# Fourteen first loads ahead of the core-number branch, one tensor shared by the stages, and no barriers around the branches, in an eight-core encoder layer

## The chip, the cores and the metric

The kernel is one program for the 8 cores of one Trainium2 chip. Each core runs the same program and branches on its core number to the code of its role. The metric is the device time of the slowest core, in microseconds (us). Before the change the median of 3 runs is 1620.03 us (1619.64 to 1624.62).

## What is computed

```python
u = rms_norm(h, mix_norm_gain)
aq, ak, av, dqkv, dgate, da, db = jnp.split(u @ w_in, SPLITS, axis=-1)
o_att = rms_norm(chunked_rel_attention(aq, ak, av, ...), att_out_gain)      # own chunk of 64 + 8 before it
dq, dk, dv = jnp.split(causal_short_conv(dqkv, dn_conv_w), 3, axis=-1)      # 4 taps, then SiLU
o_dn = rms_norm(gated_delta_rule(dq, dk, dv, log_decay, beta), dn_out_gain) * silu(dgate)
h = h + concatenate([o_att, o_dn]) @ w_out
h = h + square(relu(rms_norm(h, ffn_norm_gain) @ w_ff1)) @ w_ff2
```

x is 2 x 8192 x 1024 in float32, the feed-forward width is 4096, and there are 8 attention heads of 64 and 4 delta heads of 128. The delta rule runs over the whole sequence, so a core that owns a late part of it must first carry the state through all that comes before.

## The kernel before, in words

Each batch element belongs to four cores (0 to 3, 4 to 7). Core j owns 10, 9, 7 or 6 blocks of 256 rows and runs all blocks ahead of them as well, for the state alone. `role(npre, nown)` writes the code of one role, so the program holds it four times, and each core jumps to its own copy.

A role has three stages. The **deep** stage (functions `pe_deep`, `act_deep`, `dve_deep`, `pool_deep`, `sp_deep`) normalises x, projects it, convolves and runs the delta rule. The **attention** stage (`pe_att` and so on) projects q, k and v again for the owned rows, does the band attention, adds the residual and writes h, while it loads and converts the feed-forward weights. The **feed-forward** stage (`pe_ffn` and so on) does both large products. The order of instructions on each engine is written out by hand, by half steps `hs` and quarter steps `a = 4 * hs + st`; all data is moved by the queue of SyncE (SP). Each stage is a `Block`, which ends in a barrier of all engines, and a stage that owns semaphores ends in a further barrier, a clearing of them, and a barrier.

Ahead of the roles stands a constants stage (L111 to L143). SP loads `cst` (identity, ones, triangle, block mask, two masks), `small` (gains and other columns) and the first four tiles of x (`x_tok`, L119); VectorE (DVE), ScalarE (ACT) and GpSimd (POOL) make a few constants from them. A barrier ends it. Then each engine loads the core number from memory (L1890), branches on `who < 2` and again on the core itself, with a barrier of all engines after each branch (L1892 to L1909). Roles 0 fall through both branches, roles 1 and 2 jump once, roles 3 jump twice. At the end roles 0, 1 and 2 jump over the code behind them.

The start of the deep stage is this. ACT squares the four tiles with a row sum (`square_x`, L682). POOL makes the scale of each row from the sums (L1034 to L1038), TensorE (PE) spreads it over the partitions (`row_scale`, L514), ACT copies it to `rbc` (L696), and DVE multiplies the transposed x with it into `uA` (`first_u`, L865). Meanwhile SP has loaded the transposed x (`x_fm` and `xTq`, L1188 and L1167) and four pieces of `w_in` (`first_weight`, L1185), and, as soon as a tile of `x_tok` is squared, the next tile into its place (L1195). On ACT the order is: four squares, `rbc`, piece 0 of the weights (L689), the square of the fifth tile, pieces 1 to 3. The first projection of PE (`project`, L579) waits for `uA` and all four pieces.

Of the kernel before, what the change touches and what calls it, by code (L numbers as in the profile page):

```python
# [7 lines left out]
F32 = mybir.dt.float32  # L8
BF16 = mybir.dt.bfloat16
# [3 lines left out]
D = 1024  # L13
# [11 lines left out]
def build_program():  # L25
# [24 lines left out]
    with root:  # L50
# [17 lines left out]
        ident_f = SB(root, "ident_f", [128, 128])  # L68
        ones_f = SB(root, "ones_f", [128, 128])
# [41 lines left out]
        with ExitStack() as st:  # L111
            cst_f = SB(st, "cst_f", [128, 6, 128])
            s_cst, s_sml, s_nexp = sems(st, "cst sml nexp")
            with nc.Block() as block:
                def sp_const(e):
                    e.dma_start(out=cst_f[:], in_=cst).then_inc(s_cst, 16)
                    e.dma_start(out=smallt[:], in_=small).then_inc(s_sml, 16)
                    for i in range(4):
                        e.dma_start(out=x_tok[i], in_=xs[i * 128:(i + 1) * 128, :]).then_inc(s_xtok[i], 16)  # L119

                def dve_const(e):
                    e.wait_ge(s_cst, 16)
                    e.wait_ge(s_sml, 16)
                    e.tensor_copy(out=ident_f[:], in_=cst_f[:, 0, :])
                    e.tensor_copy(out=ones_f[:], in_=cst_f[:, 1, :])
                    e.tensor_scalar(out=qg8, in0=qg, scalar1=0.125, scalar2=None, op0=ALU.mult)
                    e.wait_ge(s_nexp, 1)
                    e.tensor_scalar(out=nexpA, in0=nexpA, scalar1=-1.0, scalar2=None, op0=ALU.mult)

                def act_const(e):  # L130
                    e.wait_ge(s_sml, 16)
                    e.activation(out=nexpA, in_=alog, func=AF.Exp).then_inc(s_nexp, 1)

                def pool_const(e):
                    e.wait_ge(s_cst, 16)
                    e.tensor_copy(out=ident_bf[:], in_=cst_f[:, 0, :])
                    e.tensor_copy(out=ones_bf[:], in_=cst_f[:, 1, :])
                    e.tensor_copy(out=blk_bf[:], in_=cst_f[:, 3, :])

                block.sync(sp_const)  # L140
                block.vector(dve_const)
                block.scalar(act_const)
                block.gpsimd(pool_const)  # L143

        def role(npre, nown):
# [8 lines left out]
            with ExitStack() as s1:  # L154
# [8 lines left out]
                tri_f = SB(s1, "tri_f", [128, 128])  # L163
# [24 lines left out]
                xTq = [SB(s1, f"xTq{i}", [128, 2, 512]) for i in range(2)]  # L188
# [10 lines left out]
                cqT = [SB(s1, f"cqT{i}", [128, 4, 512], BF16) for i in range(3)]  # L199
                sqk = SB(s1, "sqk", [128, 8, 512], BF16)  # L200
# [34 lines left out]
                stg = [cqT[i][:].rearrange("p h n -> p (h n)").bitcast(F32) for i in range(3)]  # L235
                stg.append(sqk[:, 0:4, :].rearrange("p h n -> p (h n)").bitcast(F32))
                s_wl = sems(s1, "wl0 wl1 wl2 wl3")
                s_wk, s_wc, s_ml, s_abl, s_mk, s_ms, s_dgw = sems(s1, "wk wc ml abl mk ms dgw")
                s_xt = sems(s1, "xt")[0]
                s_xq = pair(s1, "xq")  # L240
# [106 lines left out]
                def pe_deep(e):  # L347
# [183 lines left out]
                    def decays(s):  # L531
                        b7_free(("de", s))
                        e.wait_ge(s_gs, (7 if s >= SPRE else 5) + gs0(s))
                        e.matmul(b7[:, 0:16], lhsT=tri_f[:], rhs=gg4[:, 0, 0:16], start=True, stop=True)
                        e.matmul(b7[:, 16:32], lhsT=ones_f[:], rhs=gg4[:, 0, 0:16], start=True, stop=True)
                        g_ = flat(gg4[:])
                        e.matmul(b7[:, 128:256], lhsT=g_, rhs=tri_f[:], start=True, stop=False)
                        e.matmul(b7[:, 128:256], lhsT=flat(uu[:, 0, :, :]), rhs=ident_f[:], start=False, stop=True)
                        e.matmul(b7[:, 256:384], lhsT=g_, rhs=ntri_f[:], start=True, stop=False)
                        m = e.matmul(b7[:, 256:384], lhsT=flat(uu[:, 1, :, :]), rhs=ident_f[:], start=False, stop=True)  # L540
                        if s >= SPRE:
                            e.matmul(b7[:, 384:512], lhsT=g_, rhs=tri_f[:], start=True, stop=False)
                            m = e.matmul(b7[:, 384:512], lhsT=flat(uu[:, 2, :, :]), rhs=ident_f[:], start=False, stop=True)
# [617 lines left out]
                def sp_deep(e):  # L1161
# [29 lines left out]
                    for i in range(4):  # L1191
                        first_weight(i)
# [807 lines left out]
```

## Time and profile before

| what | us |
|---|---|
| median of 3 runs | 1620.03 |
| the profiled execution, its own time | 1624.52 |
| its span, on the slowest core (core 1) | 1623.1 |
| spans of cores 0 to 3 | 1505.5, 1623.1, 1606.8, 1619.8 |
| spans of cores 4 to 7 | 1513.8, 1611.9, 1612.7, 1621.5 |
| PE busy on core 1 | 1410.0 (87%) |

The span runs from the first to the last instruction of a core. The own time of an execution is slightly longer than the span of its slowest core, here by 1.4 us. Cores 1 and 5 have the same role, as have 2 and 6, 3 and 7, 0 and 4. Busy time of an engine counts neither branches nor waits nor the issuing of DMAs; in the rows these stand under the engine's name with a q (SPq, ACTq, PEldq).

### The profile page before, as it was taken

Reading aid. Unit: us, or ns where it says so; the run is one execution under the profiler, and the core shown is the slowest. Engines: PE = TensorE matmul, PEld = TensorE weight load, DVE = VectorE, ACT = ScalarE, POOL = GpSimd, SP = SyncE. Lnnn points to the kernel's source line nnn. Section 1 sums busy time; section 2 is a strip of 40 time slices with the busy share of each in tenths; the row PEclk is TensorE's granted clock in tenths of the full one; section 3 lists DMA queues with packets and bytes.
Section 4 is the critical chain, followed back from the end, with each engine's and each line's share of the span. In section 5 each row is a group of like instructions: output and inputs, shape, how many; then the busy total and the mean of one; then the engine's idle time right before and its main releaser. Section 6 shows DMA issues by size and latency. Waiting matters only on the chain. (4 is left out here: it accounts for less than half of the span.)

```text
span 1623.1 us, 40586 instructions; the slowest of 8 cores (1505.5 to 1623.1 us)
## 1 busy us (share of the span) xinstructions
PE 1410.0 (87%) x14576; PEld 849.8 (52%) x14576; DVE 613.9 (38%) x1151; ACT 762.1 (47%) x1521; POOL 694.3 (43%) x967
## 2 busy tenths in 40 slices
PE   0589999999999999649888888738999999999997
PEld 0245555555555655523444444317775676577563
DVE  1337666565667777753333333432001000100100
ACT  2445666655666566655546455505422342233210
POOL 2654666465565644348334321104542342244230
PEclk9998999999999999759999999968999999999999
DMA  7733332232221101236343544474022012012101
GB/s 213 232 106 108 103 119 82 78 106 58 88 67 54 55 27 55 79 92 189 122 144 104 180 128 162 143 252 165 26 79 74 19 66 78 19 61 79 53 14 67
DMA packets 51858, 160.21 MB, mean 99 GB/s; under 512 B 5824, under 2 KB 6080, under 8 KB 50112
## 3 DMA queue, kind: packets, MB, share of 16 engines
q1 hardware_dynamic: 51648, 157.46, 30.0%
q8 instruction: 126, 2.06, 0.5%
q14 instruction: 84, 0.69, 0.1%
HBM read 132.27 MB, written 25.17 MB: 97 GB/s over the span
## 5 line engine op out<-in xcount | busy, mean ns | idle before, releaser
L1841 POOL TENSOR_TENSOR aT<-rz 128x256 bf16<-128x256 f32 x288 | 177.5, 618 | 310.0 <-ACT rz L1787 309.5
L579 PE MATMUL ps<-uA,WW 128*128 128x512 bf16 x800 | 199.8, 388 | 19.7 <-ACT WW L689 19.7
L1787 ACT ACTIVATE rz<-ps 128x256 f32<-128x256 f32 x288 | 110.5, 385 | 183.2 <-PE ps L1728 177.6
L1728 PE MATMUL ps<-nT,W1a 128*128 128x256 bf16 x1728 | 191.9, 274 | 1.3 <-ACT nT L1775 1.3
L1728 PEld LDWEIGHTS ps<-nT,W1a 128*128 128x128 bf16 x1728 | 169.7, 98 | 23.5 <-issue 1.7
L579 PEld LDWEIGHTS ps<-uA,WW 128*128 128x128 bf16 x800 | 78.3, 100 | 112.4 <-issue 29.7
L1494 ACT ACTIVATE PT<-ps 128x512 bf16<-128x512 f32 x160 | 86.6, 594 | 86.5 <-PE ps L1407 86.5
L593 PE MATMUL ps<-prw,dgw 128*128 128x512 bf16 x400 | 107.4, 392 | 13.3 <-ACT prw L739 12.3
L1832 DVE TENSOR_TENSOR hr<-ps,hr 128x512 f32<-128x512 f32 x36 | 24.9, 692 | 226.3 <-PE ps L1743 226.3
L748 ACT ACTIVATE thb<-ps 128x512 f32<-128x512 f32 x118 | 70.3, 596 | 81.5 <-PE ps L593 81.4
L1378 PE MATMUL ps<-uA,WW 128*128 128x512 bf16 x352 | 86.5, 391 | 23.6 <-PEq L154 7.9
L633 ACT ACTIVATE ABt<-ps 128x1024 bf16<-128x1024 f32 x76 | 77.6, 1021 | 48.8 <-PE ps L389 37.5
L1804 DVE TENSOR_SCALAR nb<-hn,fss 128x1024 bf16<-128x1024 f32 x9 | 6.8, 753 | 237.1 <-ACT fss L1765 237.1
L739 ACT ACTIVATE prw<-ps 128x512 bf16<-128x512 f32 x100 | 59.7, 597 | 70.0 <-PE ps L579 68.3
L1447 PE MATMUL ps<-Wout,catT 128*128 128x512 bf16 x288 | 70.7, 390 | 21.6 <-DVE akT L1542 10.0
L1050 POOL TENSOR_TENSOR uA<-xTq,rbc 128x1024 bf16<-128x1024 f32 x36 | 84.8, 2355 | 0.0
L1743 PE MATMUL ps<-catdn,aT 128*128 128x512 bf16 x324 | 75.8, 379 | 0.0
L784 DVE TENSOR_TENSOR XY<-ps,XY 128x512 bf16<-128x512 f32 x95 | 65.3, 688 | 23.9 <-PE ps L417 22.9
L1743 PE MATMUL ps<-WW,aT 128*128 128x512 bf16 x288 | 73.9, 379 | 0.0
L1610 POOL TENSOR_SCALAR W1a<-stgA,smallt 128x1024 bf16<-128x1024 f32 x24 | 68.0, 2845 | 0.6 <-DMA stgA<-w_ff 0.6
L1743 PE MATMUL ps<-uA,aT 128*128 128x512 bf16 x288 | 68.0, 379 | 0.0
L1775 ACT ACTIVATE nT<-ps 128x1024 bf16<-128x1024 bf16 x9 | 9.2, 1024 | 120.0 <-PE ps L1714 120.0
(259 smaller groups left out, 2990.8 us busy)
## 6 DMA issues: line engine op xcount, KB each, us to landing
stgA<-w_ff SPq DMA_DIRECT2D x55, 512.0 KB, 5.0
xTq<-xsT SPq DMA_DIRECT2D x38, 512.0 KB, 4.1
xtok<-xs SPq DMA_DIRECT2D x32, 512.0 KB, 3.8
xres<-xs SPq DMA_DIRECT2D x18, 512.0 KB, 4.8
out<-xres SPq DMA_DIRECT2D x18, 512.0 KB, 5.5
hn<-out SPq DMA_DIRECT2D x18, 512.0 KB, 5.1
hr<-out SPq DMA_DIRECT2D x18, 512.0 KB, 4.1
out<-hr SPq DMA_DIRECT2D x18, 512.0 KB, 2.7
```

Of the source, the lines that this page charges most:

```text
L579: m = e.matmul(bank[:, 0:512], lhsT=Wc(kt, c0, c0 + 128), rhs=U[:, kt, :], start=(kt == 0), stop=(kt == 7))
L593: m = e.matmul(ps[q % 2][:, 0:512], lhsT=dgw[:, p, j, :], rhs=prw[:, p, j:j + 512], start=(j == 0), stop=(j == 3))
L633: e.activation(out=ABt[l % 2][:].rearrange("p i a h c -> p (i a h c)"), in_=ps23[:, 0:1024], func=AF.Copy).then_inc(s_AB, 1)
L748: e.activation(out=thb[NSI[q] % 2][:], in_=ps[q % 2][:, 0:512], func=AF.Tanh, scale=0.5).then_inc(s_th, 1)
L1050: e.tensor_tensor(out=uT[s % 2][:, 2 * i:2 * i + 2, :], in0=x_, in1=rbc[:].unsqueeze(1).to_broadcast([128, 2, 512]), op=ALU.mult).then_inc ...
L1378: x_ = e.matmul(bank[:, 0:512], lhsT=WinA[:, kt, c0:c0 + 128], rhs=U[:, kt, :], start=(kt == 0), stop=(kt == 7))
L1447: x_ = e.matmul(ps[4 + a_ % 3][:, 0:512], lhsT=catT[i % 2][:, kt * 128:(kt + 1) * 128], rhs=Wout[:, kt, half * 512:(half + 1) * 512], star ...
L1494: e.activation(out=flat(PT[par][n % 2][:]), in_=ps[par][:, 0:512], func=AF.Exp, bias=(hmask if kb < 4 else 0.0)).then_inc(s_xp[par], 1)
L1728: m = e.matmul(ps[z % 4][:, 0:SBT], lhsT=W1c(kt, ft), rhs=nT[ob % 2][:, kt, :], start=(kt == 0), stop=(kt == 7))
L1743: m = e.matmul(ps[4 + half][:, 0:512], lhsT=aT[ob % 2][:, ft, tt * 128:(tt + 1) * 128], rhs=W2p[ft][:, half * 512:(half + 1) * 512], start ...
L1787: e.activation(out=rz[z % 2][:], in_=ps[z % 4][:, 0:SBT], func=AF.Relu).then_inc(s_rz, 1)
L1841: e.tensor_tensor(out=aT[ob % 2][:, ft, :], in0=rz[z % 2][:], in1=rz[z % 2][:], op=ALU.mult).then_inc(s_aT, 1)
```

## The change: what it does

- One tensor `arena` of 128 x 15872 bfloat16, allocated for the whole program, takes the place of several tensors of each stage. In the deep stage it holds the staging of weights, `cqT`, `sqk`, `xTq` and the constants `cst_f`; in the attention stage `stgA`, `xres`, `catT`, `nrm`, `sq`, `cat`; in the feed-forward stage `fstg`, `hn`, `hr`, `nb`, `rz`.
- The constants stage is gone. `first_loads` issues on SP, ahead of the branch: `cst`, `small`, four tiles of `x_tok`, two of `x_fm`, two of `xTq` and the four weight pieces. The other engines go to the core number at once. `ident_f`, `ones_f` and `tri_f` are read in place in `arena`. What the engines did in the constants stage now stands at the start of each role.
- The two small loads of masks and triangle in the deep stage (L1196, L1197) are gone.
- The barriers after the branches and at the end of the branches are gone, and so are the feed-forward stage's `Block` with its barrier and the clearing of its semaphores with its two. SP waits for the last two stores after the branches have joined.

```diff
+        arena = SB(root, "arena", [128, 15872], BF16)
...
+        cst_f = view(14336, 1536, F32).rearrange("p (a n) -> p a n", a=6)
+        cqT = [view(2048 * i, 2048).rearrange("p (h n) -> p h n", h=4) for i in range(3)]
+        sqk = view(6144, 4096).rearrange("p (h n) -> p h n", h=8)
+        xTq = [view(10240 + 2048 * i, 2048, F32).rearrange("p (a n) -> p a n", a=2) for i in range(2)]
+        stgK = [view(2048 * i, 2048, F32) for i in range(4)]
...
-            with nc.Block() as block:
-                def sp_const(e):
-                    e.dma_start(out=cst_f[:], in_=cst).then_inc(s_cst, 16)
...
+        def first_loads(e):
+            e.dma_start(out=cst_f, in_=cst).then_inc(s_cst, 16)
+            e.dma_start(out=smallt[:], in_=small).then_inc(s_sml, 16)
+            for i in range(4):
+                e.dma_start(out=x_tok[i], in_=xs[i * 128:(i + 1) * 128, :]).then_inc(s_xtok[i], 16)
+            for i in range(2):
+                e.dma_start(out=x_fm[i], in_=xsT[256 * i:256 * i + 256, 0:512].rearrange("(a p) n -> p a n", p=128)).then_inc(s_xfm[i], 16)
+            for i in range(2):
+                e.dma_start(out=xTq[i], in_=xsT[512 + 256 * i:768 + 256 * i, 0:512].rearrange("(a p) n -> p a n", p=128)).then_inc(s_xq[i], 16)
+            for i in range(4):
+                e.dma_start(out=stgK[i].rearrange("p (a n) -> p a n", a=2), in_=w_in[256 * i:256 * i + 256, 2048:2560].rearrange("(a p) n -> p a n", p=128)).then_inc(s_kl[i], 16)
+
+        first_loads(nc.sync)
...
+                    e.wait_ge(s_sml, 16)
+                    e.activation(out=nexpA, in_=alog, func=AF.Exp).then_inc(s_nexp, 1)
                     for hs in HALVES:
...
                     clear_columns()
+                    e.wait_ge(s_cst, 16)
+                    e.tensor_copy(out=ident_bf[:], in_=ident_f)
+                    e.tensor_copy(out=ones_bf[:], in_=ones_f)
+                    e.tensor_copy(out=blk_bf[:], in_=cst_f[:, 3, :]).then_inc(s_cc, 1)
...
-                    for i in range(2):
-                        e.dma_start(out=x_fm[i], in_=xsT[256 * i:256 * i + 256, 0:512].rearrange("(a p) n -> p a n", p=128)).then_inc(s_xfm[i], 16)
-                    load_part(2)
-                    load_part(3)
-                    for i in range(4):
-                        first_weight(i)
+
                     for i in range(4):
                         e.wait_ge(s_sx, i + 1)
                         e.dma_start(out=x_tok[i], in_=xs[512 + i * 128:640 + i * 128, :]).then_inc(s_xtok[i], 16)
-                    e.dma_start(out=Odn[:, 0:2, :], in_=cst[:, 4:6, :]).then_inc(s_ml, 16)
-                    e.dma_start(out=tri_f[:], in_=cst[:, 2, :]).then_inc(s_ml, 16)
...
-                with nc.Block() as block:
-                    block.tensor(pe_ffn)
...
+                pe_ffn(nc.tensor)
...
         who = nc.partition_id() % 4
         with nc.If(who < 2):
-            nc.all_engine_barrier()
             with nc.If(who == 0):
-                nc.all_engine_barrier()
                 role(*ROLES[0])
             with nc.Else():
-                nc.all_engine_barrier()
                 role(*ROLES[1])
-            nc.all_engine_barrier()
...
+        for tt in range(TT):
+            nc.sync.wait_ge(s_last[tt], 16)
```

SP's queue, from the core number to the first loads of role 0's deep stage. Before (the four loads of `x_tok`, L119, stand just ahead of these rows):

```order
L1890 TENSOR_LOAD partition_id_ptr [waits barrier_Pool_Activation_PE_DVE_SP_release]
L1890 TENSOR_LOAD partition_id
L1900 REGISTER_ALU
L1900 COMPARE_AND_BRANCH
L1896 REGISTER_ALU [waits barrier_Pool_Activation_PE_DVE_SP_release]
L1896 COMPARE_AND_BRANCH
L1241 UNCONDITIONAL_BRANCH [waits barrier_Pool_Activation_PE_DVE_SP_release]
L1188 DMA WW<-xsT 128x2x512 x2
L1167 DMA xTq_1<-xsT 128x2x512 x2
L1185 DMA cqT_1<-w_in 128x2x512 x3
L1185 DMA sqk<-w_in 128x2x512
L1195 DMA WW<-xs 128x1024 [waits s_sx_1] x4
```

With the change:

```order
L127 DMA WW<-xs 128x1024 x4
L129 DMA WW<-xsT 128x2x512 x2
L131 DMA arena<-xsT 128x2x512 x2
L133 DMA arena<-w_in 128x2x512 x4
L1874 TENSOR_LOAD partition_id_ptr
L1874 TENSOR_LOAD partition_id
L1880 REGISTER_ALU
L1880 COMPARE_AND_BRANCH
L1878 REGISTER_ALU
L1878 COMPARE_AND_BRANCH
L1230 UNCONDITIONAL_BRANCH
L1186 DMA WW<-xs 128x1024 [waits s_sx_1] x4
```

The eight loads of transposed x and weights now stand ahead of the two loads of the core number and the branches; the reload of `x_tok` stands first behind them, and no barrier lies between.

ACT's queue over the same stretch. Before:

```order
L132 ACTIVATE smallt<-smallt 128x4 [waits s_sml_0]
L114 UNCONDITIONAL_BRANCH
L1890 TENSOR_LOAD partition_id_ptr [waits barrier_Pool_Activation_PE_DVE_SP_release]
L1890 TENSOR_LOAD partition_id
L1900 REGISTER_ALU
L1900 COMPARE_AND_BRANCH
L1896 REGISTER_ALU [waits barrier_Pool_Activation_PE_DVE_SP_release]
L1896 COMPARE_AND_BRANCH
L1238 UNCONDITIONAL_BRANCH [waits barrier_Pool_Activation_PE_DVE_SP_release]
L682 ACTIVATE WW,xss<-WW 128x1024 [waits s_xtok0_0]
L682 ACTIVATE WW,xss<-WW 128x1024 [waits s_xtok1_0]
```

With the change:

```order
L1874 TENSOR_LOAD partition_id_ptr [waits barrier_Pool_Activation_PE_DVE_SP_release]
L1874 TENSOR_LOAD partition_id
L1880 REGISTER_ALU
L1880 COMPARE_AND_BRANCH
L1878 REGISTER_ALU
L1878 COMPARE_AND_BRANCH
L1227 UNCONDITIONAL_BRANCH
L736 ACTIVATE smallt<-smallt 128x4 [waits s_sml_0]
L667 ACTIVATE WW,xss<-WW 128x1024 [waits s_xtok0_0]
L667 ACTIVATE WW,xss<-WW 128x1024 [waits s_xtok1_0]
```

The small exponential moved from ahead of the branches to behind them; the core number is now the first thing that ACT does.

## Rows read from the trace of the kernel before

**Rows 1.** Cores: span and mean granted TensorE clock
```profile
core 1: 1623.1 us, clock 0.959
...
core 5: 1611.9 us, clock 0.963
...
core 7: 1621.5 us, clock 0.958
```

**Rows 2.** Chain that ended last, core 1: start us, us, what
```profile
1090.96 3.59 DMA hn<-out
...
1558.94 55.27 PE ps L1743 x256
```

**Rows 3.** Waits in the first 48 us of core 1: total us, times, longest
```profile
PE ps L579 <- ACT WW L689: 19.7, 1, 19.7
...
ACT WW L682 <- DMA WW<-xs: 5.6, 1, 5.6
```

**Rows 4.** Timeline, core 7: start us, us, instruction, [idle before, releaser]
```profile
1.97 1.94 SPq L119 DMA_DIRECT2D WW<-xs  x4
...
4.54 0.29 POOL L136 CAST ident_bf<-cst_f 128x128 bf16<-128x128 f32 x1 [3.85 <-DMA cst_f<-cst]
...
5.96 0.21 ACT L132 ACTIVATE smallt<-smallt 128x4 f32<-128x4 f32 x1
...
20.65 1.28 ACT L682 ACT_TABLE_LOAD   x1 [14.48 <-PEq L1906]
...
24.51 0.16 POOL L1107 MEMSET ex<- 128x80 f32 x1 [3.30 <-issue]
...
31.83 0.60 ACT L696 ACTIVATE rbc<-ps 128x512 f32<-128x512 f32 x1 [5.62 <-PE ps L514]
32.53 2.36 DVE L865 TENSOR_TENSOR uA<-WW,rbc 128x1024 bf16<-128x1024 f32 x2 [26.09 <-ACT rbc L696]
...
43.32 1.06 ACT L682 ACTIVATE WW<-WW 128x1024 f32<-128x1024 f32 x1 [5.66 <-DMA WW<-xs]
...
48.28 2.29 PE L579 MATMUL ps<-uA,WW 128*128 128x512 bf16 x5 [16.55 <-ACT WW L689]
```

**Rows 5.** Windows, core 1: us, busy by engine, PEclk, DMA share, GB/s
```profile
8.00:10.00 2.00, 0.00 (x0) 0.00 (x0) 0.00 (x0) 0.00 (x0) 0.00 (x0) 1.00 0.99 324
...
14.00:16.00 2.00, 0.00 (x0) 0.00 (x0) 0.00 (x0) 0.00 (x0) 0.00 (x0) 1.00 0.03 8
...
20.00:22.00 2.00, 0.00 (x0) 0.00 (x0) 0.00 (x0) 2.00 (x5) 0.04 (x1) 1.00 0.63 204
...
30.00:32.00 2.00, 0.00 (x0) 0.00 (x0) 1.89 (x2) 0.00 (x0) 0.00 (x0) 1.00 1.01 333
```

**Rows 6.** Lines L1890, L1896 and L1897, core 1: ns min/median/max, start us
```profile
L1890 SPq TENSOR_LOAD <-partition_id_ptr x1: 2222/2222/2222, 7.2 to 7.2; - x1
...
L1890 SPq TENSOR_LOAD <-partition_id x1: 1843/1843/1843, 9.4 to 9.4; - x1
...
L1896 PEldq COMPARE_BRANCH  x1: 4340/4340/4340, 12.1 to 12.1; - x1
...
L1897 ACTq DRAIN  x1: 45/45/45, 15.5 to 15.5; - x1
```

**Rows 7.** DMA issues of the page: KB each, us from issue to landing
```profile
xtok<-xs SPq DMA_DIRECT2D x32, 512.0 KB, 3.8
```

**Rows 8.** Line L579, first and last start: core 1, then core 5
```profile
L579 PE MATMUL ps<-uA,WW x800: 377/379/634, 47.2 to 624.6; 128*128 128x512 bf16 x160
...
L579 PE MATMUL ps<-uA,WW x800: 377/379/634, 44.1 to 614.6; 128*128 128x512 bf16 x160
```

**Rows 9.** Lines L1879 and L1900 of core 1, then L1879 of core 7
```profile
L1879 SPq EVENT_SEMAPHORE  x2: 17/17/17, 1615.5 to 1617.7; - x2
...
L1900 PEldq COMPARE_BRANCH  x2: 92/2150/4208, 11.5 to 1618.9; - x2
...
L1879 SPq EVENT_SEMAPHORE  x2: 17/17/17, 1618.1 to 1620.4; - x2
```

More of the change, by code:

```diff
@@ L78, in build_program @@
         s_xfm = sems(root, "xfm0 xfm1")
+        s_xq = pair(root, "xq")
+        s_kl = sems(root, "wl0 wl1 wl2 wl3")
+        s_cst, s_sml = sems(root, "cst sml")
+        s_last = pair(root, "last")
+        F_SEMS = sems(root, "Fwl0 Fwl1 Fwc Fnl0 Fnl1 Fhl0 Fhl1 Frs FnA FnD Fpn FnTd FnTa Fpz Frz FaT Fpo Fob")
         ps01 = [root.enter_context(nc.psum_tensor(f"ps{i}", [128, 512], F32)) for i in range(2)]
@@ L233, in role @@
                 orc = SB(s1, "orc", [128, 4])
[L235 to L238, printed above, removed]
+                stg = stgK
+                s_wk, s_wc, s_abl, s_mk, s_ms, s_dgw, s_nexp, s_cc = sems(s1, "wk wc abl mk ms dgw nexp cc")
                 s_xt = sems(s1, "xt")[0]
-                s_xq = pair(s1, "xq")
                 s_us = sems(s1, "us")[0]
@@ L959, in masks @@
                                         in1=mg.unsqueeze(2).to_broadcast([128, 8, 8]), op=ALU.mult).then_inc(s_mk, 1)
+                    e.wait_ge(s_sml, 16)
+                    e.tensor_scalar(out=qg8, in0=qg, scalar1=0.125, scalar2=None, op0=ALU.mult)
+                    e.wait_ge(s_nexp, 1)
+                    e.tensor_scalar(out=nexpA, in0=nexpA, scalar1=-1.0, scalar2=None, op0=ALU.mult)
                     for hs in HALVES:
@@ L1274, in role @@
                 orc = SB(s1, "orcA", [128, 1])
-                cat = SB(s1, "catA", [128, 512], BF16)
-                catT = [SB(s1, f"catT{i}", [128, D], BF16) for i in range(2)]
-                xres = [SB(s1, f"xres{i}", [128, D]) for i in range(2)]
+                cat = view(15360, 512)
+                catT = [view(10240 + 1024 * i, 1024) for i in range(2)]
+                xres = [view(6144 + 2048 * i, 2048, F32) for i in range(2)]
                 s_wl = sems(s1, "Awl0 Awl1 Awl2")
@@ L1874, in sp_ffn @@
                             e.wait_ge(s_ob, 4 * ob + 2 * tt + 2)
-                            e.dma_start(out=out_d[row0:row0 + 128, :], in_=hr[tt][:]).then_inc(s_ost[tt], 16)
+                            e.dma_start(out=out_d[row0:row0 + 128, :], in_=hr[tt]).then_inc(s_ost[tt] if ob + 1 < nown else s_last[tt], 16)
                         if ob + 1 < nown:
                             load_res(ob + 1)
-                    for tt in range(TT):
-                        e.wait_ge(s_ost[tt], 16 * nown)
-                with nc.Block() as block:
-                    block.tensor(pe_ffn)
-                    block.scalar(act_ffn)
-                    block.vector(dve_ffn)
-                    block.gpsimd(pool_ffn)
-                    block.sync(sp_ffn)
+                pe_ffn(nc.tensor)
+                act_ffn(nc.scalar)
+                dve_ffn(nc.vector)
+                pool_ffn(nc.gpsimd)
+                sp_ffn(nc.sync)
             s13.close()
```

162 lines of the change are left out of this document (64 added, 98 removed).

## The prediction

> **What bounds the kernel now.** I read the spans of the cores first [rows 1]. Cores 1 and 7 end within 1.6 us of each other, so a gain counts only as far as both roles have it. The chain that ended last says what the end hangs on [rows 2]. It runs from the first load of the feed-forward stage at 1091 us to TensorE's last products at 1614.2, and the span ends 9 us later, with one addition and one store between. In the stages' middle the change moves no instruction. So the change can act at the head and at the tail, and I read both.
>
> At the head TensorE does almost nothing for 47 to 48 us. The waits of core 1 name the cause in two steps [rows 3]. Its first projection waits 19.7 us for ScalarE's weight conversion, and ScalarE waited before that 5.6 us for the reloaded x tile. On core 7, which jumps twice, the deep stage begins at 20.6 us, the fifth square at 43.32 and the projection at 48.28 [rows 4]. From the fifth square to the projection it is 4.96 us of unbroken ScalarE work (one square, six conversions), so **the landing of the fifth x tile sets the start**. That tile is the ninth large load behind the branch. The windows of core 1 show the loss [rows 5]: 324 GB/s while the first tiles land, 8 GB/s while the engines branch, and 333 GB/s again only at 30 us. The head is bound by bytes that are asked for late.
>
> **The change, part by part.**
>
> *Bytes.* The 14 loads are 12 of 0.524 MB, 0.39 MB and 0.05 MB, 6.7 MB in all. By 12 us the present kernel has moved 2.5 MB (the four tiles and the two small tensors). The other 4.2 MB would follow without a gap. At 324 to 333 GB/s [rows 5] they take 13 us, so the burst ends near 25 us, and the fifth tile (1.6 us more, and about 1 us of landing) is there at 28. At 204 GB/s, the slowest filled window of the head [rows 5], 4.2 MB take 20.6 us and the tile is there at 37.
>
> *SP's own path to that tile.* SP issues 14 loads at 0.48 us each (four in 1.94 us, the first two ahead of them from about 1.0 [rows 4]), done at 8 us, or at 11 if its queue backs up. The core number takes 2.2 + 1.8 us [rows 6]. A jump costs 4.3 us on TensorE and 3.5 on ScalarE (from about 12.0, beside TensorE's 12.1, to 15.5 [rows 6]). Core 7 pays two: 8 to 11, plus 4.1, plus 7 to 8.7, plus 0.3, is 19.4 to 24.1 us. A load lands 3.8 us after issue on a short queue [rows 7]: 23 to 28. Bytes and path nearly tie; I take 29 for core 7, one above the later, and 28 for core 1 with its one jump.
>
> *ScalarE and the rest.* ScalarE starts the core number at about 1.1 us, where SP starts its loads, instead of 7.2 [rows 6], and meets no barrier. On core 7 it is in the role at 1.1 + 4.1 + 0.2 + 2 x 4.0 = 13.4 instead of 20.65 [rows 4]. Table load (1.3), the small exponential (0.2, the only addition here) and four squares (1.05 each) take 5.7, and `rbc` starts 5.6 later, its wait for TensorE [rows 4]: 24.7. It ends at 25.3, and piece 0 (two conversions, 1.3 by the six above) is done at 26.6. That is ahead of the tile at 29, so these costs are covered; if the cover goes they count in full. GpSimd's three casts (0.3 us each [rows 4]) lie under the squares. VectorE's four products into `uA` take 4.7 us after `rbc` (two in 2.36 [rows 4]), to 30.1, under the conversions. The masks and triangle come with `cst`. Two small loads less count nothing; they stood behind the tile. The later reloads and pieces 4 to 6 keep their order and waits, and move with the start.
>
> *Head.* First projection at 29 + 5.0 = 34.0 on core 7 instead of 48.3: **14.3 us**. On core 1 28 + 5.0 = 33.0 instead of 47.2: 14.2. Bounds: 9 less, if the burst goes at 204 GB/s, and 2 more, if SP and bytes both come at their early end.
>
> *Does a shift carry to the end?* Cores 1 and 5 have one role. They start 3.1 us apart and end the projections 10.0 apart [rows 8]; the further 7 go with the granted clock, 0.959 against 0.963 [rows 1]. A late start is not made up. I take the carry as whole; the lower bound is none.
>
> *Tail.* On core 7 the last store has landed at 1620.4 [rows 9] and the span ends at 1621.5: three barriers and a clearing, 1.1 us, go. Core 1 jumps at its end. TensorE's jump starts at 1618.9 and takes 4.2 us to 1623.1 [rows 9]. Now TensorE may jump at 1614.2, under SP's work. SP jumps when it has issued the last store, at 1615.5 instead of 1618.9 [rows 9], and waits for the landing behind the jump: **3.4 us**, between 1.1 (the barriers alone) and 4.7 (a jump wholly hidden).
>
> A rule bears on the jumps. The Trainium skill, Runtime: NRT & Kernel Launch, Instruction fetch mechanics, says that a taken branch out of the two pages that the engine holds must fetch its target before it goes on. The trace agrees, with 4.3 us [rows 6].
>
> *Sum.* Core 7: 1621.5 - 14.3 - 1.1 = 1606.1. Core 1: 1623.1 - 14.2 - 3.4 = 1605.5. The slowest span falls by 17.0, and the profiled execution's own 1624.5 to 1607.5. It stands 4.5 above the median of 1620.0. In this execution core 1 led by clock, as core 5 beside it shows; a median one should have the roles closer, and so gain what core 7 gains, 15.4. **Forecast 1605 us.**
>
> **The rivals.**
>
> *Fetches slowed by the burst.* The code of the role is now fetched while the DMA engines are full; before, it was fetched at 8 GB/s [rows 5]. The nearest price of one more fetch is GpSimd's 3.3 us with nothing to wait for, just after the branch [rows 4]. Two jumps that each cost 3.3 more put core 7's tile at 28 + 6.6 = 35, the projection at 40 and the gain at 8.3 + 1.1: 1611. For it: the shares of DMA in the burst are near 1. Against: no fetch under full load ends on the path here to be read. Chance 0.17.
>
> *Fetches behind the burst.* If a jump waits until all data ahead of it has moved, ScalarE and SP of core 7 get out of the second jump at 25 + 4.3 = 29.3. From there it is 5.7 + 5.6 + 0.6 + 1.3 + 5.0 = 18.2 us to the projection, 47.5: gain 0.8 + 1.1, 1618, no change. If the burst also goes at 204 GB/s, ending at 32.6, the second jump ends at 36.9, the projection starts at 55.1 and the time is 1620 + 6.8 - 1.1 = 1626, slower. The point that decides is the end of the second jump: from 31.2 us on (48.3 + 1.1 - 18.2) the kernel loses, from 36.1 by over 0.3%. For it: one set of DMA engines serves both. Against: data and code have queues of their own in the page. The Trainium skill, DMA: Bandwidth & Descriptors, Queues, rings and completion order, says that a DMA engine takes turns between queues packet by packet; by that a fetch waits for a packet or two, the first rival and not this one. Chances: 0.07 with no change, 0.03 slower.
>
> *The head as forecast, but not the carry.* The clock or waits in the deep stage take back most of it, leaving under 4.9 us. For it stand the 7 us between equal roles [rows 8]. 0.03.
>
> **How the numbers follow.** The forecast has 0.70. The three times shown spread over 5 us from run to run. Downwards the head's bound of 2, the tail's of 1.3 and half that spread give 1599. Upwards the first rival with half the spread reaches 1613, and the slow bound of the head (9, a time of 1614) lies just past it. The range 1599 to 1613 so leaves out the two later rivals and the far ends, under 2 in 10. A measurement of this kernel can tell 0.3%, 4.9 us, from no change. Faster by more: 0.88 (forecast, first rival, and all but a little of their spread). Within: 0.09. Slower: 0.03.
>
> **What would show it.** After the change the windows from 2 to 26 us should show 260 to 330 GB/s without a gap. ScalarE's first square should start near 11 us on core 1 and 15 on core 7, SP's reload at 19 to 24, the fifth square at 28 to 29, the projection at 33 to 34, all later stages earlier by the same 14 us, and SP's last wait should be the last instruction. A second jump past 31 us, a window under 200 GB/s before 20 us, or a start that is early and projections that do not end earlier would prove me wrong.

## The result and the profile after

The changed kernel's median is 1614.86 us, beside 1623.65 us for the kernel before in the same measurement (11 runs each). The ratio is 0.9951, with a 95% interval of 0.994 to 0.9963: faster by about 8 us. The forecast was 15, with a time of 1605 and a range up to 1613. Medians are over all runs, ratios only over those in which neither half of the chip (cores 0 to 3, 4 to 7) ran slower at a lower clock, 8 of the changed kernel's 11, and in the traced execution of six_ahead below it was cores 0 to 3 that did. The profiled execution has an own time of 1615.92 us, and these are the cores that answer to [rows 1], with core 3, now the slowest, added:

```profile
core 1: 1593.7 us, clock 0.966
...
core 3: 1614.8 us, clock 0.952
...
core 5: 1601.0 us, clock 0.963
...
core 7: 1610.7 us, clock 0.960
```

The medians of cores 1 and 5 fell from 1615.8 and 1616.1 (21 runs of the kernel before) to 1604.0 and 1604.2, those of cores 3 and 7 from 1619.3 and 1619.2 to 1610.9 and 1608.7. Before, the two roles were 3 us apart; now cores 3 and 7, which jump twice, are 5 to 7 us behind cores 1 and 5 by these medians, though in three of eight runs another core was the slowest.

The head of core 7 answers to [rows 4] (timeline: start us, us, instruction, idle time before it and what ended it):

```profile
6.53 7.65 SPq L133 DMA_DIRECT2D arena<-w_in  x4
...
17.45 0.29 POOL L1120 CAST ident_bf<-arena 128x128 bf16<-128x128 f32 x1 [0.20 <-POOL mhalf L1099]
...
18.00 1.28 ACT L736 ACT_TABLE_LOAD   x1 [18.00 <-issue]
...
19.41 1.04 ACT L667 ACTIVATE WW<-WW 128x1024 f32<-128x1024 f32 x1
...
25.73 1.06 ACT L667 ACTIVATE WW<-WW 128x1024 f32<-128x1024 f32 x1 [5.18 <-issue]
...
31.16 2.56 SPq L1186 DMA_DIRECT2D WW<-xs  x4
...
33.96 0.60 ACT L681 ACTIVATE rbc<-ps 128x512 f32<-128x512 f32 x1 [5.00 <-PE ps L499]
...
36.09 1.06 ACT L667 ACTIVATE WW<-WW 128x1024 f32<-128x1024 f32 x1 [0.32 <-DMA WW<-xs]
...
41.06 1.44 PE L564 MATMUL ps<-uA,WW 128*128 128x512 bf16 x3 [7.20 <-ACT WW L674]
```

The first projection starts at 41.06 instead of 48.28: a gain of 7.2 us where 14.3 was forecast. The reader is to see three things. ScalarE enters the role at 18.0, not at 13.4. It then stands still for 5.18 us between the first and the second square on "issue", that is, for nothing that the profile shows as a releaser, no load and no engine. And SP's reload goes out at 31.16, not at 19 to 24. The fifth square waits only 0.32 us for its tile: **two late paths end together**, ScalarE's own and SP's. Before, the same square waited 5.66 us for its tile [rows 4]. Core 3, the slowest, shows the same pair, both some 2 us later:

```profile
33.31 1.98 SPq L1186 DMA_DIRECT2D WW<-xs  x4
...
37.89 1.06 ACT L667 ACTIVATE WW<-WW 128x1024 f32<-128x1024 f32 x1
```

Its tile landed at 37.75, and ScalarE was free for it at 37.8.

The lines of the core number and the branches on core 7 answer to [rows 6] (ns min/median/max, then first and last start in us):

```profile
L1874 SPq TENSOR_LOAD <-partition_id_ptr x1: 1000/1000/1000, 14.2 to 14.2; - x1
...
L1880 ACTq COMPARE_BRANCH  x1: 45/45/45, 3.2 to 3.2; - x1
...
L1880 PEldq COMPARE_BRANCH  x1: 6860/6860/6860, 4.5 to 4.5; - x1
...
L1880 SPq COMPARE_BRANCH  x1: 45/45/45, 16.4 to 16.4; - x1
...
L1883 ACTq COMPARE_BRANCH  x1: 45/45/45, 9.7 to 9.7; - x1
...
L1883 PEldq COMPARE_BRANCH  x1: 7297/7297/7297, 11.6 to 11.6; - x1
...
L1883 SPq COMPARE_BRANCH  x1: 45/45/45, 25.8 to 25.8; - x1
```

Only TensorE's rows carry the jump in the branch's duration. On the other engines it is read from one branch to the next instruction. TensorE's jumps cost 6.9 and 7.3 us, where the same jumps took 3.8 and 3.6 on this core before and 4.3 on core 1 [rows 6]. ScalarE pays 6.5 (3.2 to 9.7) and 8.3 (9.7 to 18.0), SP 9.5 (16.4 to 25.8) and 5.3 (25.8 to 31.16). On core 3 it is otherwise: SP's two jumps took 4.2 and 3.8 us there (25.2 to 33.3), as the burst was then thinning out, and it was late because its 14 issues ended at 17.9 and the core number took another 7.2.

The windows of core 7 answer to [rows 5] (us, busy by engine, PEclk, DMA share, GB/s):

```profile
4.00:6.00 2.00, 0.00 (x0) 0.00 (x0) 0.00 (x0) 0.00 (x0) 0.00 (x0) 1.00 1.00 325
...
16.00:18.00 2.00, 0.00 (x0) 0.00 (x0) 0.00 (x0) 0.00 (x0) 1.33 (x8) 1.00 0.99 237
...
22.00:24.00 2.00, 0.00 (x0) 0.00 (x0) 0.00 (x0) 0.00 (x0) 0.00 (x0) 1.00 0.76 255
24.00:26.00 2.00, 0.00 (x0) 0.00 (x0) 0.00 (x0) 0.28 (x1) 0.00 (x0) 1.00 0.52 155
26.00:28.00 2.00, 0.00 (x0) 0.00 (x0) 0.00 (x0) 2.00 (x5) 0.00 (x0) 1.00 0.38 147
28.00:30.00 2.00, 0.00 (x0) 0.00 (x0) 0.00 (x0) 0.95 (x2) 0.72 (x2) 1.00 0.17 51
30.00:32.00 2.00, 0.18 (x1) 0.21 (x2) 0.00 (x0) 0.00 (x0) 1.53 (x2) 1.00 0.01 4
```

From 2 to 24 us there is no gap, and the mean is 283 GB/s (11 windows from 195 to 341). Then the burst thins out: the DMA share falls to 0.52, 0.38 and 0.17, and the last of the 14 loads has landed at 30.8 us, not at 25. At 30 to 32 us the DMA engines stand idle again, as at 14 to 16 before [rows 5], because SP is still in its second jump.

The end answers to [rows 9]: SP's last two waits (L1886), of core 1 and then of core 7.

```profile
L1886 SPq EVENT_SEMAPHORE  x2: 17/17/17, 1593.6 to 1593.6; - x2
...
L1886 SPq EVENT_SEMAPHORE  x2: 17/17/17, 1608.4 to 1610.7; - x2
```

On core 1 TensorE's last product ends 5.0 us before the end of the span, where it was 8.95 before. On core 7 it is 3.55 instead of 4.65. The store's landing is hidden under SP's jump on core 1, and is the last thing on core 7.

### The profile page after: what moved, and what is told of

Read it like the earlier page. It is cut to its first block and busy times, and to the rows that moved or that the text cites. A ratio compares the mean times of both kernels' runs of the same rounds, so it can differ in the third digit from the quotient of the medians.

```text
span 1614.8 us, 47200 instructions; the slowest of 8 cores (1503.5 to 1614.8 us)
## 1 busy us (share of the span) xinstructions
PE 1404.8 (87%) x17288; PEld 853.8 (53%) x17288; DVE 743.8 (46%) x1435; ACT 823.5 (51%) x1521; POOL 815.7 (51%) x1094
## 5 line engine op out<-in xcount | busy, mean ns | idle before, releaser
L1828 POOL TENSOR_TENSOR aT<-arena 128x256 bf16<-128x256 f32 x192 | 117.9, 617 | 197.0 <-ACT arena L1774 196.6
L564 PEld LDWEIGHTS ps<-uA,WW 128*128 128x128 bf16 x1120 | 106.5, 99 | 122.6 <-issue 16.4
L1041 POOL TENSOR_TENSOR uA<-arena,rbc 128x1024 bf16<-128x1024 f32 x60 | 141.1, 2352 | 2.8 <-DMA arena<-xsT 2.5
L1774 ACT ACTIVATE arena<-ps 128x256 f32<-128x256 f32 x192 | 73.2, 383 | 118.4 <-PE ps L1715 110.4
L1715 PE MATMUL ps<-nT,W1a 128*128 128x256 bf16 x1152 | 128.8, 275 | 1.3 <-ACT nT L1762 1.3
L1715 PEld LDWEIGHTS ps<-nT,W1a 128*128 128x128 bf16 x1152 | 113.4, 99 | 16.6 <-issue 1.7
L771 DVE TENSOR_TENSOR XY<-ps,XY 128x512 bf16<-128x512 f32 x160 | 109.8, 686 | 26.6 <-PE ps L402 25.2
L991 POOL TENSOR_TENSOR KV<-KV,sc 128x512 bf16<-128x512 bf16 x64 | 66.5, 1039 | 82.1 <-DVE KV L791 82.1
L1092 POOL TENSOR_TENSOR arena<-ckT 128x512 bf16<-128x512 bf16 x64 | 67.1, 1049 | 50.9 <-DVE ckT L919 50.9
L401 PEld LDWEIGHTS ps<-XY,ABt 64*64 64x64 bf16 x1280 | 53.3, 110 | 73.9 <-issue 73.4
L811 DVE SCALAR_TENSOR_TENSOR Rb<-ps,sc,KV 128x128 bf16<-128x128 f32 x256 | 72.0, 344 | 20.5 <-PE ps L335 19.9
L401 PE MATMUL ps<-XY,ABt 64*64 64x64 bf16 x1280 | 70.8, 197 | 10.3 <-DVE XY L771 10.3
```

Source lines behind the costliest of these rows:

```text
L401: e.matmul(ps[4][LO, c_:c_ + 64], lhsT=Q[LO, i, 0 if st == 5 else 1, h, :], rhs=X[LO, j, :], start=True, stop=True)
L564: m = e.matmul(bank[:, 0:512], lhsT=Wc(kt, c0, c0 + 128), rhs=U[:, kt, :], start=(kt == 0), stop=(kt == 7))
L771: e.tensor_tensor(out=flat(X[:]), in0=ps[4][:, 0:512], in1=flat(X[:]), op=ALU.add).then_inc(s_XY, 1)
L1041: e.tensor_tensor(out=uT[s % 2][:, 2 * i:2 * i + 2, :], in0=x_, in1=rbc[:].unsqueeze(1).to_broadcast([128, 2, 512]), op=ALU.mult).then_inc ...
L1715: m = e.matmul(ps[z % 4][:, 0:SBT], lhsT=W1c(kt, ft), rhs=nT[ob % 2][:, kt, :], start=(kt == 0), stop=(kt == 7))
L1828: e.tensor_tensor(out=aT[ob % 2][:, ft, :], in0=rz[z % 2], in1=rz[z % 2], op=ALU.mult).then_inc(s_aT, 1)
```

## The experiments

Three readings of the missing 7 us were set against each other. A: the jumps fetch code while the DMA engines are full, and cost twice as much. B: the burst's bytes set the start. C: SP's path does (slow issues, a core number read under load, then its jumps). "First projection" is that of TensorE in the profiled execution. Each ratio is to the kernel before, measured beside it. One execution is a rough measure of a start: with the head's code unchanged, core 1's first projection stands at 47.3 us in the kernel before and at 43.5 in tail_only; those of cores 3 and 7 differ by up to 1.5.

| kernel | median us | ratio, 95% interval | first projection, core 1 / 3 / 7 |
|---|---|---|---|
| before | 1623.65 | | 47.3 / 48.4 / 48.3 |
| changed | 1614.86 | 0.9951, 0.994 to 0.9963 | 37.0 / 42.9 / 41.1 |
| late_first | 1613.65 | 0.9938, 0.9916 to 0.996 | 37.0 / 38.0 / 37.8 |
| tail_only | 1621.17 | 0.9988, 0.9971 to 1.0006 | 43.5 / 46.9 / 48.5 |
| no_burst | 1621.59 | 0.9991, 0.9979 to 1.0004 | 42.3 / 51.8 / 51.6 |
| six_ahead | 1619.23 | 0.9968, 0.9954 to 0.9982 | 41.6 / 45.0 / 47.0 |
| head_barriers | 1621.97 | 0.999, 0.997 to 1.0009 | 44.5 / 49.5 / 50.0 |
| id_first | 1613.18 | 0.9938, 0.9917 to 0.9959 | 39.0 / 41.8 / 39.2 |
| fifth_ahead | 1614.39 | 0.9947, 0.9926 to 0.9968 | 34.8 / 45.4 / 44.6 |
| fifth_ahead_mid | 1607.15 | 0.991, 0.989 to 0.993 | 33.4 / 34.0 / 31.0 |
| mid_only | 1610.56 | 0.9931, 0.9915 to 0.9947 | 37.5 / 37.4 / 38.0 |

### The same loads, without a burst under the jumps (no_burst)

```diff
-        first_loads(nc.sync)
...
+                    first_loads(e)
                     for i in range(4):
                         e.wait_ge(s_sx, i + 1)
                         e.dma_start(out=x_tok[i], in_=xs[512 + i * 128:640 + i * 128, :]).then_inc(s_xtok[i], 16)
```

> The changed kernel with its 14 first loads issued behind the branch, in the role: no load is under way during the jumps. Theory A: each jump falls back to 3.5 to 4.3 us (6.6 to 8.3 with the loads ahead); SP of core 7 reaches the role at about 13 us, 14 loads then take 20 to 28 us, the first projection comes at 40 to 45. The time 1611 to 1617. Theory B (bytes): the jumps stay as long as with the loads ahead, and the first projection comes 11 us later than in the changed kernel, at 52, time 1624. Theory C: SP's 14 issues, with the same short queue, still take 12 us in all, but behind the jumps.

TensorE's two jumps on core 7 (the two lines of the branches, ns, then start in us):

```profile
L1880 PEldq COMPARE_BRANCH  x1: 3734/3734/3734, 2.9 to 2.9; - x1
...
L1883 PEldq COMPARE_BRANCH  x1: 5013/5013/5013, 6.8 to 6.8; - x1
```

The jumps fall back to 3.7 and 5.0 us; with the loads under way they took 6.9 and 7.3, with the same code and the same branches. This is what A expected of them (3.5 to 4.3), and B did not. SP's own pair, which is the one on the path, gains less: 4.1 and 6.2 us (2.5 to 6.6 and 6.7 to 12.85) against 9.5 and 5.3. The start is where B put it (51.6 for 52), and later than A's 40 to 45; the time of 1621.59 misses A's 1611 to 1617 and lies nearer B's 1624. SP is in the role at 12.85, as expected, but its first load takes 4.36 us to issue and lands 8.2 us after it was begun, the 14 issues take 17 us (C had 12), and the loads need until 45.2.

```profile
12.85 4.36 SPq L124 DMA_DIRECT2D arena<-cst  x1
```

So the order "jump fast, then ask" is worth no more than the kernel before with its shorter end. The early loads pay for themselves even at the price of slow jumps.

How a fetch is held up shows in the trace itself. ScalarE and GpSimd of core 7 branch at 3.19 us. These are the DMA queues in the changed kernel from 3.2 to 7.6 us (packets, MB, share of 16 engines), and then from 7.6 to 8.0:

```profile
DMA packets 534, 1.40 MB, mean 317 GB/s; under 512 B 182, under 2 KB 182, under 8 KB 534
## 3 DMA queue, kind: packets, MB, share of 16 engines
q1 hardware_dynamic: 534, 1.40, 101.7%
```
```profile
q1 hardware_dynamic: 37, 0.13, 106.9%
q14 instruction: 2, 0.02, 22.6%
```

In no_burst the same branches are at 2.53, and from 3.4 to 4.0 us there is this:

```profile
q14 instruction: 4, 0.03, 19.1%
q8 instruction: 1, 0.02, 13.2%
```

The first packet of code starts 4.6 us after the branch under load and 1.0 us without. The packet itself is short in both (0.6 and 0.5 us), so the wait lies ahead of the packet. ScalarE's stall between the squares (20.55 to 25.73 us) reads alike: no packet of code starts from 16.9 to 22.4 us, and five do in the stall. The queues from 20.5 to 25.7 us:

```profile
q1 hardware_dynamic: 579, 1.10, 70.1%
q14 instruction: 4, 0.03, 1.9%
q8 instruction: 1, 0.02, 1.1%
```

The Trainium skill, DMA: Bandwidth & Descriptors, Queues, rings and completion order, says that a DMA engine changes queues only when it has drained a whole packet of typically 9 to 17 descriptors, 64 at most. If a line of the trace is one such descriptor (534 in 4.4 us on 16 engines, 0.13 us each), that is an estimate of 1.2 to 2.2 us per turn, 8.4 at most; the 3.6 us of extra wait measured here lie above the typical turn and below the longest. So the queue's turn can be the cause, but no run here shows the turns themselves. Nor does any tell a core's own loads from those of the other seven, as every edit changes all cores at once.

### Who jumps: the order of the branches (late_first, mid_only)

```diff
+        with nc.If(who >= 2):
+            with nc.If(who == 3):
+                role(*ROLES[3])
...
+        with nc.Else():
+            with nc.If(who == 1):
+                role(*ROLES[1])
```

> The branches in another order: role 3 (cores 3, 7) falls through both, roles 1 and 2 jump once as before, role 0 (cores 0, 4, with 100 us to spare) jumps twice. Theory A, fetches slowed by the burst: each jump under the burst costs 6 to 8 us, so cores 3 and 7 lose two of them; their first projection comes at 36 to 39 us (as core 0's 36.0) instead of 41 to 43, cores 0 and 4 take over 41 to 43 or later; their span falls by 3 to 6 less up to 3 for the jump that role 3 now has at its end; the slowest span is then any of roles 1 to 3, the time 1607 to 1611. Theory B, the burst's bytes set the start: cores 3 and 7 stay at 41 to 43, the time at 1611 to 1615. Theory C, SP's issues held up by the full queue and its late core number: about half of it, 38 to 41.

Without a jump, the first projection of cores 3 and 7 starts at 38.0 and 37.8 instead of 42.9 and 41.1; cores 0 and 4, with the two jumps, at 37.7 and 42.2 (36.0 and 39.0 in the changed kernel), core 0 earlier than A had it. The start is A's (36 to 39), by 3.3 to 4.9 us, though at the edge of C's 38 to 41, since SP loses its jumps too: its reload went out at 20.5 on core 7. The fifth square still started at 32.8, so with both engines early the bytes bind next. The time of 1613.65 us misses A's 1607 to 1611 and lies in B's range, for a reason that the expectation had priced at up to 3: a role that falls through at the head jumps twice at the end. On core 3 TensorE's last product ends 8.2 us before the span's end instead of 3.55, which takes back 4.7. A jump is not saved by falling through; it is paid at the other end.

```diff
-        who = nc.partition_id() % 4
-        with nc.If(who < 2):
-            with nc.If(who == 0):
-                role(*ROLES[0])
+        core = nc.partition_id()
+        who = core % 4
+        odd = core % 2
+        with nc.If(odd == 1):
+            with nc.If(who == 1):
+                role(*ROLES[1])
             with nc.Else():
-                role(*ROLES[1])
+                role(*ROLES[3])
         with nc.Else():
             with nc.If(who == 2):
                 role(*ROLES[2])
             with nc.Else():
-                role(*ROLES[3])
+                role(*ROLES[0])
```

> The changed kernel with the order of the branches of the last run alone (role 1 falls through both, roles 3 and 2 jump once at the head and once at the end, role 0 jumps twice at the head), without the fifth tile ahead. It splits the 7 us between the changed kernel and the last run. Theory A (one slow jump less on cores 3 and 7; then the burst and the reload behind it are the bound, as on cores 1 and 2 of the changed kernel): first projection of cores 1 to 3 and 5 to 7 at 36 to 38, the ends at 5.0 (roles 2, 3) and 8.3 us (role 1), the time 1608 to 1612, so that the order gives 3 to 5 and the early fifth tile the other 2 to 4. If the early tile alone made the gain: cores 3 and 7 stay at 41 to 43 and the time is 1613 to 1616.

All numbers fell where A put them: 37.4 to 38.1 on cores 1, 3, 5 and 7, and 1610.56 us; by the ratios, whose intervals overlap a little, it is some 3 us better than the changed kernel. ScalarE's stall between the squares is gone as well: on core 7 it is in the role at 11.3 instead of 18.0, and its four squares run without a break from 12.7 to 17.0. One jump at each end costs cores 3 and 7 a start at 38 and an end of 5.0, against 41 to 43 and 3.55. The two double-jump places of the code go to role 0, which has 100 us to spare, and to role 1.

### SP's path and ScalarE's path (id_first, fifth_ahead)

```diff
+        who = nc.partition_id() % 4
         first_loads(nc.sync)
...
-        who = nc.partition_id() % 4
```

> The changed kernel with the core number read ahead of the 14 loads: no load of the number under the burst (7.2 us on SP of core 3 in the changed kernel, 2 on core 7), and 1.4 us later first loads. Theory C (SP's path sets cores 3 and 7): SP of core 3 reaches its reload at 26 to 28 instead of 33.3, the first projection comes at 37 to 38 there, the time falls to 1608. Theory A with ScalarE's own two jumps as the bound on cores 3 and 7: rbc stays at 34 to 37 and the first projection at 41 to 44, since rbc, piece 0, the fifth square and pieces 1 to 3 follow one another there; the time 1610 to 1616, no change.

Neither expectation holds whole. On core 7 the number is read at 1.1 us, so ScalarE branches at 2.5 and again at 5.87, before the burst holds up its first jump, and `rbc` comes at 28.4 instead of 34.0 (32.2 instead of 36.0 on core 3). Its own path was expected to stay. But the start gains only 1.8 and 1.1 us, and the time of 1613.18 us is A's, since SP now ends last. Its reload on core 3 goes out at 32.5, where C had 26 to 28: without the core number its jumps start at 18.5 instead of 25.2, fall under the burst, and take 14.1 us instead of 8.0. Core 7:

```profile
20.21 1.06 ACT L668 ACTIVATE WW<-WW 128x1024 f32<-128x1024 f32 x1 [4.87 <-issue]
...
28.44 0.60 ACT L682 ACTIVATE rbc<-ps 128x512 f32<-128x512 f32 x1 [5.00 <-PE ps L500]
...
28.69 2.58 SPq L1187 DMA_DIRECT2D WW<-xs  x4
...
34.26 1.06 ACT L668 ACTIVATE WW<-WW 128x1024 f32<-128x1024 f32 x1 [4.00 <-DMA WW<-xs]
```

The fifth square, which waited 0.32 us for its tile in the changed kernel, waits 4.00 here. The other side of the pair takes SP out instead: the fifth tile is loaded ahead of the branch.

```diff
+        x_fifth = WW[:, 2048:4096].bitcast(F32)
+        s_x5 = sems(root, "xfifth")[0]
...
+                if i == 0:
+                    e.dma_start(out=x_fifth, in_=xs[512:640, :]).then_inc(s_x5, 16)
...
+                        if i == 4:
+                            x_ = x_fifth
+                            e.wait_ge(s_x5, 16)
...
+                        if i == 2:
+                            e.wait_ge(s_sx, 5)
...
-                    for i in range(4):
+                    for i in range(1, 4):
```

> The changed kernel with the fifth tile of x loaded ahead of the branch, behind weight piece 0, into the place of pieces 2 and 3 of the converted weights, so that the fifth square waits neither for SP nor for the end of the burst (SP's reloads start with the sixth tile). Cores with one jump or none (0, 1, 2): the projection waits for piece 3 alone, at 34 to 36 instead of 36 to 38. Cores 3 and 7: theory A (ScalarE's own path, rbc at 34 to 36) gives 34.5 + 1.0 + 3.9 and so 39.5 to 42, a gain of 1 at most; theory C (SP's path) gives 36 to 38, a gain of 5. The time 1609 to 1613 by A, 1606 to 1609 by C.

Cores 1 and 2 start at 34.8 and 34.0, as expected of both. Cores 3 and 7 miss both forecasts, and on the bad side: 45.4 and 44.6. Core 7's waits of ScalarE (us in total, times, longest) and its timeline:

```profile
ACT L745 <- issue: 21.4, 1, 21.4
...
ACT WW L674 <- issue: 5.7, 1, 5.7
...
ACT rbc L690 <- PE ps L503: 5.0, 1, 5.0
```
```profile
28.67 1.06 ACT L674 ACTIVATE WW<-WW 128x1024 f32<-128x1024 f32 x1 [5.74 <-issue]
...
37.94 0.60 ACT L690 ACTIVATE rbc<-ps 128x512 f32<-128x512 f32 x1 [5.00 <-PE ps L503]
...
44.62 1.86 PE L568 MATMUL ps<-uA,WW 128*128 128x512 bf16 x4 [6.77 <-ACT WW L683]
```

The time of 1614.39 us misses both ranges too. Here ScalarE's two jumps and a stall, now just before the first square, cost 7.4, 10.9 and 5.7 us, and the first square starts at 28.7. With SP off the path ScalarE's own path is left, and with 0.5 MB more of burst its jumps and stall took longer in this execution. So on cores 3 and 7 both paths are late, ScalarE's by fetches, SP's by fetches on core 7 and by its issues and the core number on core 3, and removing one leaves the other. The order of the branches helps because it takes a jump from both, and the stall from ScalarE.

### Part of the burst, the barriers, the end (six_ahead, head_barriers, tail_only)

```diff
+        def next_loads(e):
             for i in range(2):
                 e.dma_start(out=x_fm[i], in_=xsT[256 * i:256 * i + 256, 0:512].rearrange("(a p) n -> p a n", p=128)).then_inc(s_xfm[i], 16)
...
         first_loads(nc.sync)
...
+                    next_loads(e)
```

> The changed kernel with only six loads ahead of the branch (cst, small, four tiles of x, 2.5 MB) and the other eight in the role. Theory A: the first jump is still slowed (6 to 8 us), the second one, from about 12 us, comes back to about 4; ScalarE of cores 3 and 7 is in the role 3 us earlier than in the changed kernel, the burst is asked for in two parts, the first projection at 39 to 42, the time 1609 to 1614, no slower than the changed kernel. Theory B: bytes asked for later come later; first projection at 44 to 46, the time 1614 to 1618. Theory C: SP's first six issues end at 4, its core number comes in at 8 and not at 18 to 25, and it reaches the role by 16 to 18.

The jumps did as A says, 7.3 us for TensorE's first on core 7 and 5.1 for its second; the start did not, with 47.0 and 45.0 on cores 7 and 3. As in no_burst, eight loads asked for behind the jumps land too late: B's 44 to 46, or a little more. By the ratios, 0.9968 against 0.9951, the kernel is some 3 us worse than the changed one, with intervals that overlap; its 1619.23 us are above the ranges of A and B. SP was in the role at 18.5, where C had 16 to 18.

```diff
         with nc.If(who < 2):
+            nc.all_engine_barrier()
             with nc.If(who == 0):
+                nc.all_engine_barrier()
                 role(*ROLES[0])
```

> The changed kernel with the barriers after the two branches back. All engines then wait for SP, which is done with its 14 issues at 14 to 18 us and has the core number at 16 to 25. Theory A (each engine's own jumps under the burst) and theory C (SP's path) both expect the head to be lost on cores 3 and 7: ScalarE enters the role at 30 to 33 instead of 18 to 21, first square at 32 or later, rbc at 41, first projection at 47 to 49, the time within 3 us of the kernel before, 1619 to 1624. Cores 1, 2: rbc at 34, projection at 41 to 43. If the early entry were worth nothing (theory B, bytes), cores 1 and 2 would stay at 37 to 38 and cores 3 and 7 below 44.

ScalarE of core 7 loads its table at 32.7 instead of 18.0, and the first projections are back at 44.5 to 50.0, later than expected by up to 1 us on cores 3 and 7 (47 to 49) and by 1.5 to 4.7 on cores 1 and 2 (41 to 43); the time is where it was expected. Early loads without the removal of the barriers are worth nothing, as the removal without the early loads is (no_burst).

```diff
-                with nc.Block() as block:
-                    block.tensor(pe_ffn)
...
+                pe_ffn(nc.tensor)
...
-            nc.all_engine_barrier()
+        for tt in range(TT):
+            nc.sync.wait_ge(s_last[tt], 16)
```

> The kernel before with the end of the change alone (no Block around the feed-forward stage, its semaphores not cleared, no barriers after the joins, the last stores waited for behind the branch). From TensorE's last product to the end of the span: core 1 from 8.95 to about 5.0 us, cores 3 and 7 from 4.65 to 3.55. Head unchanged (first projection 47 to 48 us on cores 1 and 7). The time falls by 1.1 to 3.5 us against the kernel before, all theories alike; a rest of the change's 8 us is then the head's.

From TensorE's last product to the end: 5.0 us on core 1, 3.55 on cores 3 and 7, the numbers of the changed kernel and of the expectation. Core 1's first projection, expected unchanged at 47 to 48, came at 43.5. The ratio, 1 to 2 us, can't be told from none.

### The early tile and the order together (fifth_ahead_mid)

The edit is that of fifth_ahead and of mid_only.

> As the last one, and the order of the branches changed: role 1 falls through both, roles 3 and 2 jump once at the head and once at the end, role 0 (100 us to spare) jumps twice at the head. By theory A the head of cores 3 and 7 costs one slow jump less: first projection at 35 to 38, the end after the last product 5.0 instead of 3.55 us; core 1 has 34 to 35 and an end of 8.3. Spans of roles 1 to 3 then within 3 us of each other, the time 1604 to 1608. If the position of the code does not matter (bytes alone), cores 3 and 7 stay as they are in the run before this one, within 1 us, and the time gets 1.5 us longer.

```profile
10.46 1.28 ACT L745 ACT_TABLE_LOAD   x1 [10.46 <-issue]
...
21.46 0.60 ACT L690 ACTIVATE rbc<-ps 128x512 f32<-128x512 f32 x1 [5.34 <-PE ps L503]
...
24.30 1.33 ACT L683 ACTIVATE WW<-arena,smallt 128x512 bf16<-128x512 f32 x2 [2.25 <-DMA arena<-w_in]
25.62 1.06 ACT L674 ACTIVATE WW<-WW 128x1024 f32<-128x1024 f32 x1
...
30.95 3.29 PE L568 MATMUL ps<-uA,WW 128*128 128x512 bf16 x8 [9.59 <-ACT WW L683]
```

On core 7 ScalarE now waits for weights, not for code, and the projection starts 1.6 us after the last piece has landed (29.4). All cores start between 31.0 and 34.7, cores 3 and 7 earlier than the expected 35 to 38. The median is 1607.15 us, a ratio of 0.991 (0.989 to 0.993): better than both kernels, and the 15 us that were forecast for the change. What is left of the head is mostly bytes.

## Why the prediction was wrong

- **Bytes: too fast by 6 us.** The prediction's 324 to 333 GB/s were two windows of 2 us. Over 22 us the burst had 283 GB/s, and its last 0.7 MB took from 24 to 30.8 at half the engines' share and less. One of its own signs of being wrong came as well, a window under 200 GB/s before 20 us (195, from 2 to 4). On core 1 SP's reload went out at 27.3 and the fifth tile landed at 31.9 (forecast 28), the projection started at 37.0 (33.0): a gain of 10.2 instead of 14.2.
- **SP's own path: the step that failed most.** It was to have its reload out at 19.4 to 24.1 on core 7, and had it at 31.2. The issues ended at 14.2 instead of 8 to 11 (four weight loads took 7.65 us), the core number took 2.0 instead of 4.1, and two jumps 14.8 instead of 7 to 8.7. The step took the price of a jump from [rows 6], where the DMA engines moved 8 GB/s, for a place that the change itself had filled. On core 3, where the reload went out at 33.3, other terms of the same step failed: the issues ended at 17.9, the core number took 7.2, and the two jumps only 8.0.
- **ScalarE: the cover was gone.** `rbc` was to come at 24.7, behind the tile's shadow; it came at 34.0 (36.0 on core 3). Two jumps cost 14.8 us instead of 8, and a stall of 5.2 us inside the squares was not in the sum at all. On core 1 the cover held: `rbc` came at 21.2, 10.8 us ahead of the fifth square.
- **Head: 7.2 us on core 7, not 14.3.** The first rival, fetches slowed by the burst, had the mechanism, and on core 7 the sizes: two jumps 6.6 dearer (6.1 to 7.8), tile at 35 (35.95), projection at 40 (41.1), a gain of 9.4 in all (8.3). The tile's time is part luck: the rival had neither the late end of the issues, 3 us at least, nor the core number that came 2 us cheaper, and these nearly cancel. It was given 0.17, with the argument that no fetch under full load could be read. That was a reason to leave it open, not against it. The forecast itself had full engines from 2 to 25 us, just where it placed the jumps.
- **Fetches behind the burst: not so.** ScalarE's jumps ended at 9.7 and 18.0, inside the burst, and not behind it. SP's second ended at 31.1 on core 7 and at 33.2 on core 3, past the 31.2 from which this rival saw a loss; core 3 still gained, as ScalarE was in the role at 20.9, where that sum has it come out with SP.
- **Carry: about whole, to 2 us or so.** The start and end gains of one execution are 8.3 us on core 7, 6.6 on core 3 and 14.1 on core 1; their medians fell by 10.5, 8.4 and 11.8. No run tests the carry by itself.
- **Tail: right on core 7, near on core 1.** It gave 1.1 us on core 7, as forecast; on core 1 3.9 where 3.4 was taken.
- **Sides not seen.** Cores 0 and 4, which do not jump at the head, start later than before (31.3 to 36.0, 32.9 to 39.0), as their fifth tile now stands behind the whole burst. That costs nothing, since they have 100 us to spare. And since the role with one jump gained 3 us more at the head and 2.8 more at the end than that with two (cores 1 and 7), the kernel's time is now in most runs that of the latter.

## What to carry to other kernels

When a change moves transfers under something that was cheap on an idle memory system (a jump, a read of the core number, an issue), price that thing under load, and if no row shows it, take the slower value as the likeliest and the idle price as the bound. Where several roles share a program, place the code of those with slack where the jumps are: first and last. When a single repair of two tied paths gives nothing, try it again with the other.

## What the runs showed of the hardware

- A taken jump at the head costs TensorE 3.4 to 5.0 us with idle or nearly idle DMA engines (kernel before and no_burst), 6.7 to 8.3 in the changed kernel with the burst under way, and 10.0 at most (fifth_ahead_mid, core 0). The wait before the first packet of code is 4.6 us instead of 1.0 on core 7.
- ScalarE stalls under the burst without a branch too: 4.3 and 5.2 us between two squares on cores 3 and 7 of the changed kernel, 4.9 to 7.8 in id_first, 5.1 and 5.7 just before the first square in fifth_ahead. On core 7 packets of code are in the trace then; before, four squares took 4.2 us in a row. It is 1.6 to 1.8 us in six_ahead, and cores 3 and 7 don't have it in mid_only, where their code stands elsewhere. That this is the next stretch of code being fetched is the likeliest reading, and was not tried by itself.
- The core number, read by SP behind the 14 loads, took 1.5 us on core 1, 2.0 on core 7, 7.2 on core 3 and 7.5 on core 0; at the very start 1.3 (id_first, core 7).
- SP's issue of a load of 0.5 MB takes 0.46 us for the first four and 1.5 to 3.3 for the last four of the burst, so SP itself is late by its own burst. That a full queue holds it up was not tried by itself.
- The end of a burst is slow: 6.0 MB of the loads had moved by 24 us on core 7, and the last 0.7 MB took 7 us more at a DMA share of 0.52 and falling. Why stays open.
